# A decoder layer on eight cores: own-token products in plain fp32 and four column groups, attention weights ahead of the value weights, and u|v gathered as one row

## The chip, the cores and the metric

The kernel runs on all 8 cores of one Trainium2 chip. The 256 tokens are split, 32 to a core; no core speaks to another, each computes the keys of all 256 tokens for itself. A core has five engines with queues of their own: TensorE (PE, with its weight loads PEld), VectorE (DVE), ScalarE (ACT), GpSimd (POOL) and SyncE (SP), which issues most transfers. The metric is the device time of one execution on the slowest core, in microseconds (us). A profile shows one core, here core 1.

## The reference, cut to what matters

```python
def reference(x, mem, positions, ...):
    h_n = rmsnorm(h, norm_mix_g)
    q_a, k_a, v_a, q_b, k_b, v_b = split(h_n @ w_in)              # (256, 512) each, 8 heads of 64
    o_a = dilated_window_attention(rope(rms(q_a)), rope(rms(k_a)), v_a)
    o_b = stick_breaking_attention(q_b, k_b, v_b)
    h = h + concat(rmsnorm(o_a), rmsnorm(o_b)) @ w_out
    mem_n = rmsnorm(mem)                                          # 256 memory tokens
    h = h + softmax(rms(rmsnorm(h) @ w_q) @ rms(mem_n @ w_k).T) @ (mem_n @ w_v) @ w_o     # 4 heads of 128
    x_n = rmsnorm(h, norm_ffn_g)
    q = x_n @ w_q_peer                                            # 8 heads, 2 halves of 128
    experts, gates = two_level_top16(q @ sub_keys.T)              # of 128 x 128 experts
    h = h + sum_k gate_k * gelu(x_n . u[expert_k]) * v[expert_k]  # u, v: (16384, 1024)
```

All is fp32. Each token asks for 8 heads x 16 experts, so a core gathers 32 x 128 rows of u and as many of v, 4 KB each.

## The kernel before, in words

**Weights.** All weight matrices are cut into 16 units of 512 columns (Q_B, K_B, ... PEER3), each into two halves a of 128 x 2048 numbers, 1 MB. The list `ORDER` sets in which order the 32 halves come. SP loads them into a ring of 6 places; a place is free when `w_used`, which PE raises after each half, says so.

**Splitting.** PE multiplies in fp32r, a form of fp32 that keeps fewer bits. To keep precision each half is split: ACT copies it to a rounded part `w_hi` (L810), and a subtraction makes the rest, `ring_lo`, in the half's place: on POOL for 18 halves (L406), on DVE for 12 (L1074), by the list `DVE_LO`. The tokens are split too (`x_hi`, `x_lo`, `m_hi`, `m_lo` for the memory). A projection of all 256 tokens is then three products for each k (L444 for rows, L464 for K_B's columns). The own tokens stand as 64 columns, 32 hi and 32 lo, in `own`: two products with 512 moving columns for each k (L476, L700), whose two halves of rows are joined by a product with a 0/1 matrix (L495, L499). Only PEER3 is multiplied unsplit (L489).

**Stages**, as PE's program has them: K_B, Q_B, K_A; the scores of attention B (stick-breaking); Q_A; the values V_B and V_A of all tokens; attention A (dilated); K_MEM; the output projection OUT0 and OUT1; V_MEM with the memory's attention in between; O_MEM; PEER0 and PEER1. The norms and the rotary turn of k_a and q_a are on DVE (`norm_and_turn`, L1174 to L1192).

**Choice and gathers.** Lanes hold 32 tokens x 4 heads, in two halves of heads. DVE takes the best 16 of each list (L1330 and on) and of their sums. POOL gathers, for each of 32 columns j, the u rows (first) and v rows (later) of 128 experts, 0.5 MB each, in the order of `GATHERS` (L423), into 20 places of 128 x 1024, 12 of them in the weight ring, free when all weights are used. DVE forms the dots with u (L1423), ACT the gelu (L1025), DVE spreads the result into `k_memt` (L1433), and PE adds up the v rows with it, two products of 512 columns for each j (L759). The second half of the choice runs after the first group of four dots (`BETWEEN`).

The lines below are the functions that the change touches.

## Time and profile before

| | us |
|---|---|
| median of 3 runs | 323.93 |
| lowest, highest | 321.68, 325.92 |
| span of the profiled execution, core 1 (slowest) | 321.0 |
| spans of the other cores | 308.9 to 318.7 |
| TensorE clock granted, mean, core 1 | 0.883 of full |

The profiled execution's own time is its span, 321.0, with what lies around the instructions of a core; the median of the runs is 2.9 above that span. The span runs from a core's first instruction to its last. Busy times of engines overlap; a group's idle time is the time its engine stood still just before it, with the releaser that ended most of it. A plain fp32 product shows as two records in the trace, an fp32r one as a single record.

### The profile page before, as it was taken

The page shows a single profiled execution, that of the slowest core. Times are in us where ns is not written, and L with a number is a line of the kernel's source. Part 1 is how long each engine was busy: PE and PEld are TensorE (multiplying, and loading weights), DVE is VectorE, ACT ScalarE, POOL GpSimd, SP SyncE. Part 2 cuts the span into 40 slices and gives each one's busy share as a digit, 9 for nine tenths or more (in the row PEclk, how much of TensorE's full clock was granted, in tenths as well). Part 3 has the DMA queues.
Part 4 walks back from the last instruction along what each step waited for, and adds up shares of the span by engine and source line. Part 5 has one row for each costly group of instructions (what it writes and reads, how often), then busy time and mean ns, then how long its engine had stood idle before and what let it go on. Part 6 is the DMA issues. An engine that isn't in the chain of part 4 may idle for free.

```text
span 321.0 us, 2817 instructions; the slowest of 8 cores (308.9 to 321.0 us)
## 1 busy us (share of the span) xinstructions
PE 231.1 (72%) x950; PEld 142.5 (44%) x950; DVE 199.0 (62%) x446; ACT 109.3 (34%) x180; POOL 162.7 (51%) x96
## 2 busy tenths in 40 slices
PE   5199998997029779968949999576401996555666
PEld 5199776675028667654847673171000221110111
DVE  0386958989993824798963558463398954333432
ACT  2476679392053544526632442141002000000000
POOL 2055508529555419391653256577105777778100
PEclk9769999999657979995975999957955899999999
DMA  6899997836600308995630684999933999999970
GB/s 114 247 338 320 344 338 259 251 132 200 176 0 2 131 5 270 304 300 201 231 132 0 247 277 129 297 329 328 330 159 112 280 311 328 320 323 326 330 274 29
DMA packets 15550, 72.40 MB, mean 226 GB/s; under 512 B 1904, under 2 KB 2160, under 8 KB 11312
## 3 DMA queue, kind: packets, MB, share of 16 engines
q1 hardware_dynamic: 6032, 38.61, 37.6%
q0 software_dynamic: 9216, 33.56, 32.0%
q10 hardware_dynamic: 288, 0.07, 0.2%
q8 instruction: 7, 0.11, 0.1%
q14 instruction: 7, 0.06, 0.1%
HBM read 72.09 MB, written 0.13 MB: 225 GB/s over the span
## 4 chain that ended last, share of the span: by engine, by line
DVE 36%; PE 24%; DMA 14%; POOL 8%; ACT 6%; issue 5%; another core or an unknown queue 4%; SPq 3%; POOLq 0%; DVEq 0%; ACTq 0%
DMA room<-weights 8%; POOL room L423 8%; PE ps L759 7%; PE ps L444 6%; DMA room<-v_rows,expert_i 6%; DVE ring_lo L1074 5%; PE ps L476 4%; ACT w_hi L810 3%; DVE stage L1187 3%; DVE room L1423 3%; DVE junk L1374 2%; SPq L355 2%; DVE turned L1273 2%; DVE stage L1180 2%
## 5 line engine op out<-in xcount | busy, mean ns | idle before, releaser
L406 POOL TENSOR_TENSOR ring_lo<-room,w_hi 128x2048 fp32r<-128x2048 f32 x18 | 87.9, 4888 | 86.3 <-ACT w_hi L810 71.0
L759 PE MATMUL ps<-room,k_memt 128*32 128x512 f32 x128 | 60.8, 619 | 41.4 <-DVE k_memt L1433 18.9
L1423 DVE SCALAR_TENSOR_TENSOR room<-room,mem_rows 128x1024 f32<-128x1024 f32 x32 | 38.6, 1233 | 32.1 <-DMA room<-u_rows,expert_i 19.9
L810 ACT ACTIVATE w_hi<-room 128x2048 fp32r<-128x2048 f32 x29 | 55.1, 1909 | 9.7 <-DMA room<-weights 8.7
L759 PEld LDWEIGHTS ps<-room,k_memt 128*32 128x32 f32 x128 | 13.3, 113 | 88.3 <-issue 68.5
L423 POOL DMA_INDIRECT room<-u_rows,expert_i x32 | 33.0, 1032 | 28.2 <-DVE room L1423 17.6
L1074 DVE TENSOR_TENSOR ring_lo<-room,w_hi 128x2048 fp32r<-128x2048 f32 x12 | 35.9, 3002 | 13.0 <-ACT w_hi L810 13.0
L423 POOL DMA_INDIRECT room<-v_rows,expert_i x32 | 34.6, 1080 | 8.6 <-issue 8.1
L476 PE MATMUL ps<-w_hi,own 128*64 128x512 f32 x64 | 27.0, 422 | 3.9 <-DVE own L1095 3.8
L1025 ACT ACTIVATE acts<-dots 128x4 f32<-128x4 f32 (+1 forms) x9 | 1.8, 205 | 72.8 <-issue 48.8
L476 PE MATMUL ps<-ring_lo,own 128*64 128x512 f32 x64 | 26.6, 415 | 0.0
L444 PE MATMUL ps<-w_hi,x_hi 128*128 128x512 f32 x48 | 20.2, 420 | 2.7 <-POOL ring_lo L406 2.1
L444 PE MATMUL ps<-ring_lo,x_hi 128*128 128x512 f32 x48 | 19.4, 404 | 0.0
L444 PE MATMUL ps<-w_hi,x_lo 128*128 128x512 f32 x48 | 19.2, 401 | 0.0
L476 PEld LDWEIGHTS ps<-w_hi,own 128*64 128x64 f32 x64 | 9.1, 143 | 11.6 <-DVE own L1095 4.2
L444 PE MATMUL ps<-w_hi,m_hi 128*128 128x512 f32 x32 | 13.7, 428 | 0.0
L444 PE MATMUL ps<-ring_lo,m_hi 128*128 128x512 f32 x32 | 12.9, 403 | 0.0
L444 PE MATMUL ps<-w_hi,m_lo 128*128 128x512 f32 x32 | 12.8, 400 | 0.0
L1047 DVE TENSOR_SCALAR shifted<-mean_of 128x1 f32<-128x1 f32 (+4 forms) x7 | 1.1, 162 | 17.8 <-ACT root_of L777 17.7
L476 PEld LDWEIGHTS ps<-ring_lo,own 128*64 128x64 f32 x64 | 9.2, 144 | 5.9 <-issue 1.0
L444 PEld LDWEIGHTS ps<-w_hi,x_hi 128*128 128x128 f32 x48 | 9.4, 196 | 5.5 <-issue 3.6
L525 PE MATMUL ps<-ident 128*128 128x128 f32 x50 | 10.3, 381 | 1.6 <-POOL ident L391 1.6
(221 smaller groups left out, 379.4 us busy)
## 6 DMA issues: line engine op xcount, KB each, us to landing
room<-weights SPq DMA_DIRECT2D x32, 1024.0 KB, 8.8
x_rows<-x SPq DMA_DIRECT2D x2, 512.0 KB, 8.7
mem_rows<-mem SPq DMA_DIRECT2D x1, 1024.0 KB, 23.6
stage<-keys SPq DMA_DIRECT2D x1, 1024.0 KB, 8.6
const<-consts SPq DMA_DIRECT2D x1, 619.0 KB, 12.6
x_rows<-x SPq DMA_DIRECT2D x4, 128.0 KB, 7.4
gain_row<-ffn_gain_row SPq DMA_DIRECT2D x1, 512.0 KB, 7.7
room<-u_rows,expert_i POOLq DMA_INDIRECT x32
```

What stands on the lines that cost most here:

```text
L355: sp.dma_start(ring[n % WSLOTS], weights[n]).then_inc(w_loaded[n % WSLOTS], 16)
L406: pool.tensor_tensor(lo_of(n), raw_of(n), hi_of(n).bitcast(F32), ALU.subtract).then_inc(pool_lo_ready, 1)
L423: pool.indirect_dma_start(out=gathered[n % GSLOTS], out_offset=None, in_=(u_rows if table == "u" else v_rows), in_offset=bass.IndirectOffs ...
L444: ins = pe.matmul(bank(b + t), x_[:, 4 * a + k, t * P:(t + 1) * P], w[:, k, :], start=(a == 0 and k == 0 and m == 0), stop=(a == 1 and k = ...
L476: ins = pe.matmul(ps[0:PARTS, b, :], own[:, 4 * a + k].rearrange("p w t -> p (w t)"), w[:, k, :], start=(first and k == 0 and m == 0), sto ...
L525: pe.matmul(ps[:, b, 0:P], ident[:], ident[:], start=True, stop=True)
L759: ins = pe.matmul(ps[0:OWN, 5 + i, :], spread[:, j, :], gathered[n % GSLOTS][:, i * 512:(i + 1) * 512], start=(j == 0), stop=(j == COLS - 1))
L810: act.activation(hi_of(n), raw_of(n), ACT.Copy).then_inc(w_hi_ready, 1)
L1074: dve.tensor_tensor(lo_of(n), raw_of(n), hi_of(n).bitcast(F32), ALU.subtract).then_inc(dve_lo_ready, 1)
L1180: chain(dve.tensor_tensor(heads, heads, hgain[0:np_, w, :].unsqueeze(1).broadcast_to([np_, n, HD]), ALU.mult))
L1187: step.on(dve.tensor_tensor(four[i][:, t], a, b, ALU.mult))
L1423: dve.scalar_tensor_tensor(gathered[n % GSLOTS], gathered[n % GSLOTS], 1.0, x_rep, ALU.mult, ALU.mult, accum_out=dots[:, j:j + 1]).then_in ...
```

## The change

The new program does six things.

- **Plain fp32 for the own tokens.** Only K_B, K_A and K_MEM are split now (`SPLIT`, six halves), hi on ACT, lo on DVE. All other halves are used as loaded. A product of own tokens (`project_own`) has the 32 tokens as stationary operand and 128 moving columns, four such products for each k, one for each quarter of the output's lanes: `ps[c * OWN:(c + 1) * OWN, ...]`. So a unit's 512 columns lie as 128 lanes x 128 columns, and one transpose turns them (`turn_part`).
- **No values.** Instead of V = X W_v and P V, `mix_rows` forms (P X), the attention's weights times the rows of x (32 tokens x 8 heads = 256 columns), and `meet_values` multiplies that by W_v, head by head, in column groups. The same for the memory with 128 columns. For this x stays in SBUF unscaled, and the norm's factors are put into keys, queries and probabilities (`root_row`, `x_root_row`).
- **Ring and order.** 8 places of weights instead of 6; K_MEM moves ahead of V_B, V_A behind half of OUT.
- **u|v in one row.** The host lays u and v side by side (16384 x 2048). POOL gathers 1 MB for each j, 28 times, and the last four in halves, and waits until the gather four before has landed. There are 12 places of 1 MB, 8 in the ring, each free with its own last weights.
- **Experts' products in four groups.** For each j four products of 256 moving columns, one to each quarter of lanes, instead of two of 512.
- Small ones: x is transposed before its norm, the first weights come in two pieces, the head gains and positions come with the other small columns.

The core of the diff:

```diff
 (Q_B, K_B, K_A, Q_A, V_B, V_A, K_MEM, OUT0, OUT1, V_MEM, Q_MEM, O_MEM, PEER0, PEER1, PEER2, PEER3) = range(16)
 ORDER = [(u, a) for u in (K_B, Q_B, K_A, Q_A) for a in range(2)]
-ORDER += [(u, a) for u in (V_B, V_A, K_MEM) for a in range(2)]
-ORDER += [(u, a) for a in (1, 0) for u in (OUT0, OUT1)]
-ORDER += [(V_MEM, 0), (Q_MEM, 0), (Q_MEM, 1), (V_MEM, 1)]
-ORDER += [(u, a) for u in (O_MEM, PEER0, PEER1, PEER2, PEER3) for a in range(2)]
+ORDER += [(K_MEM, 0), (V_B, 0), (V_B, 1), (K_MEM, 1), (OUT0, 1), (OUT1, 1), (V_A, 0), (V_A, 1), (OUT0, 0), (OUT1, 0)]
+ORDER += [(u, a) for u in (Q_MEM, V_MEM, O_MEM, PEER0, PEER1, PEER2, PEER3) for a in range(2)]
 PLACE = {half: n for n, half in enumerate(ORDER)}
 NW = len(ORDER)
 WHALF = 2048
-WSLOTS = 6
-HI_SLOTS = 5
-
-
-SPLIT = range(NW - 2)
-DVE_LO = [1, 3, 4, 7, 8, 17, 18, 21, 23, 25, 27, 29]
-POOL_LO = [n for n in SPLIT if n not in DVE_LO]
+WSLOTS = 8
+HI_SLOTS = 3
+FIRST = WHALF // 2
+
+
+SPLIT = [n for n, (u, _) in enumerate(ORDER) if u in (K_B, K_A, K_MEM)]
...
 SPAN_OF = {j: m for m, (first, last) in enumerate(SPANS) for j in range(first, last)}
-GATHERS = [("u", j) for j in range(GROUP)]
-for j in range(COLS):
-    GATHERS += [("u", j + GROUP)] * (j + GROUP < COLS) + [("v", j)]
-
-GATHERS[-14:] = [("u", 27), ("v", 23), ("u", 28), ("v", 24), ("v", 25), ("u", 29), ("v", 26), ("u", 30), ("v", 27),
-                 ("v", 28), ("u", 31), ("v", 29), ("v", 30), ("v", 31)]
-assert len(set(GATHERS)) == 2 * COLS
+HALVED = 4
+GATHERS = [("uv", j) for j in range(COLS - HALVED)]
+GATHERS += [(table, j) for table in "uv" for j in range(COLS - HALVED, COLS)]
 
 PICKED = [0, 1, 2] + list(range(GROUP, COLS + 1, GROUP))
 
 BETWEEN = 1
-GATHER_AT = {what: n for n, what in enumerate(GATHERS)}
-FIRST_SLOTS = 8
-GSLOTS = FIRST_SLOTS + WSLOTS * 2
+PAIR = 2 * D
+FIRST_SLOTS = 4
+GSLOTS = FIRST_SLOTS + WSLOTS
+IN_FLIGHT = 4
...
+        def landed(engine, table, j):
+
+            if table == "v" and j >= COLS - HALVED:
+                engine.wait_ge(v_half_done[j - (COLS - HALVED)], 16)
+            else:
+                engine.wait_ge(gather_done[j % GSLOTS], 16 * (j // GSLOTS + 1))
...
-            for n in POOL_LO:
-                if n == PLACE[V_B, 1]:
-
-                    pool.wait_ge(loaded_const, 16)
-                    pool.tensor_copy(later_r[:], constant("later")).then_inc(later_ready, 1)
-                if n == PLACE[OUT0, 0]:
-
-                    pool.wait_ge(a_out, 1)
-                    pool.memset(qp_pad, 0.0).then_inc(pads_ready, 1)
-                pool.wait_ge(w_hi_ready, SPLIT.index(n) + 1)
-                pool.tensor_tensor(lo_of(n), raw_of(n), hi_of(n).bitcast(F32), ALU.subtract).then_inc(pool_lo_ready, 1)
-
+            chain(pool.memset(row_of[:], 0.0))
...
             for n, (table, j) in enumerate(GATHERS):
-                if table == "u" and j in PICKED:
-                    pool.wait_ge(experts_ready, PICKED.index(j) + 1)
-                if n == FIRST_SLOTS:
-                    pool.wait_ge(w_used, NW)
-                if n >= GSLOTS:
-                    before, k = GATHERS[n - GSLOTS]
-                    pool.wait_ge(dots_done if before == "u" else v_used, k + 1)
+                place = gathered[j % GSLOTS]
+                if table != "v":
+                    if j in PICKED:
+                        pool.wait_ge(experts_ready, PICKED.index(j) + 1)
+                    if FIRST_SLOTS <= j < GSLOTS:
+                        pool.wait_ge(w_used, NW - WSLOTS + j - FIRST_SLOTS + 1)
+                    if j >= GSLOTS:
+                        pool.wait_ge(v_used, j - GSLOTS + 1)
+                if n >= IN_FLIGHT:
+                    landed(pool, *GATHERS[n - IN_FLIGHT - max(0, n - (COLS - HALVED) + 1) // 2])
+                if table == "uv":
+                    pool.indirect_dma_start(
+                        out=place, out_offset=None, in_=uv_rows,
+                        in_offset=bass.IndirectOffsetOnAxis(
+                            ap=expert_i[:, j // TOPK, j % TOPK:j % TOPK + 1].bitcast(U32), axis=0),
+                    ).then_inc(gather_done[j % GSLOTS], 16)
+                    continue
+                w, i = "uv".index(table), j - (COLS - HALVED)
                 pool.indirect_dma_start(
-                    out=gathered[n % GSLOTS], out_offset=None, in_=(u_rows if table == "u" else v_rows),
-                    in_offset=bass.IndirectOffsetOnAxis(ap=expert_i[:, j // TOPK, j % TOPK:j % TOPK + 1].bitcast(U32), axis=0),
-                ).then_inc(gather_done[n % GSLOTS], 16)
+                    out=place[:, w * D:(w + 1) * D], out_offset=None, in_=halves,
+                    in_offset=bass.IndirectOffsetOnAxis(ap=halved_i[:, w, i:i + 1].bitcast(U32), axis=0),
+                ).then_inc(gather_done[j % GSLOTS] if w == 0 else v_half_done[i], 16)
 
...
+            def project_rows(u, a, b, parts):
 
                 n = PLACE[u, a]
                 hi, lo = parts
-                parts_ready(n)
-                for t in tiles:
-                    for k in range(4):
-                        for m, (x_, w) in enumerate(((hi, hi_of(n)), (hi, lo_of(n)), (lo, hi_of(n)))):
+                pe.wait_ge(w_hi_ready, SPLIT.index(n) + 1)
+                for m, (x_, w) in enumerate(((hi, hi_of(n)), (lo, hi_of(n)), (hi, lo_of(n)))):
+                    if m == 2:
+                        pe.wait_ge(w_lo_ready, SPLIT.index(n) + 1)
+                    for t in range(NT):
+                        for k in range(4):
                             ins = pe.matmul(bank(b + t), x_[:, 4 * a + k, t * P:(t + 1) * P], w[:, k, :],
                                             start=(a == 0 and k == 0 and m == 0), stop=(a == 1 and k == 3 and m == 2))
-                if tiles[-1] == NT - 1:
+                ins.then_inc(w_used, 1)
+
+            def mix_rows(u, q, weighed, mixed_, evicted):
+
+                b = MIX_BANKS[u][q % 2]
+                if q >= 2:
+                    pe.wait_ge(evicted, q - 1)
+                for k in (2 * q, 2 * q + 1):
+                    for s in range(NT):
+                        ins = pe.matmul(ps[:, b, k % 2 * SEQ:][:, 0:SEQ], x_rows[:, s, k * P:(k + 1) * P],
+                                        weighed[s], start=(s == 0), stop=(s == 1))
+                ins.then_inc(mixed_, 1)
+
+            def meet_values(u, px, evicted):
+
+                for a in range(2):
+                    n = PLACE[u, a]
+                    pe.wait_ge(evicted, 2 * (a + 1))
+                    pe.wait_ge(w_loaded[n % WSLOTS], 16 * (n // WSLOTS + 1))
+                    for k in range(4):
+                        for par in range(2):
+                            for c in range(QUADS):
+                                ins = pe.matmul(ps[c * OWN:(c + 1) * OWN, BANK_OF[u], par * HD:(par + 1) * HD],
+                                                px[:, 4 * a + k, px_col(u, c, par):][:, 0:OWN],
+                                                raw_of(n)[:, k, (2 * c + par) * HD:][:, 0:HD],
+                                                start=(a == 0 and k == 0 and par == 0), stop=(a == 1 and k == 3),
+                                                skip_group_check=True)
...
+            def project_own(u, a, b, first, last):
...
+                pe.wait_ge(w_loaded[n % WSLOTS], 16 * (n // WSLOTS + 1))
                 for k in range(4):
-                    for m, w in enumerate((hi_of(n), lo_of(n))):
-                        ins = pe.matmul(ps[0:PARTS, b, :], own[:, 4 * a + k].rearrange("p w t -> p (w t)"), w[:, k, :],
-                                        start=(first and k == 0 and m == 0), stop=(last and k == 3 and m == 1))
+                    for c in range(QUADS):
+                        ins = pe.matmul(ps[c * OWN:(c + 1) * OWN, b, 0:P], turned[:, 4 * a + k, :],
+                                        raw_of(n)[:, k, c * P:(c + 1) * P],
+                                        start=(first and k == 0), stop=(last and k == 3))
...
-                pe.wait_ge(gather_done[n % GSLOTS], 16 * (n // GSLOTS + 1))
-                for i in range(2):
-                    ins = pe.matmul(ps[0:OWN, 5 + i, :], spread[:, j, :],
-                                    gathered[n % GSLOTS][:, i * 512:(i + 1) * 512], start=(j == 0), stop=(j == COLS - 1))
-                    if j == COLS - 1 and i == 0:
-                        ins.then_inc(half_summed, 1)
+                landed(pe, "v", j)
+                for q in range(QUADS):
+                    ins = pe.matmul(ps[q * OWN:(q + 1) * OWN, 5, 0:FQ], spread[:, j, :],
+                                    gathered[j % GSLOTS][:, D + q * FQ:][:, 0:FQ], start=(j == 0), stop=(j == COLS - 1))
                 ins.then_inc(v_used, 1)
```

How it moves the instructions, at three places. First POOL, from its fills on (`row_of` is a 0/1 matrix that lays rows out again; `stage` a scratch area). Before:

```order
L394 MEMSET qm_pad 128x640
L406 TENSOR_TENSOR ring_lo<-room,w_hi 128x2048 x4
L400 CAST later_r<-const 128x512
L406 TENSOR_TENSOR ring_lo<-room,w_hi 128x2048 x7
L404 MEMSET stage 128x2560
L406 TENSOR_TENSOR ring_lo<-room,w_hi 128x2048 x7
L334 TENSOR_TENSOR stage<-stage 128x4
L423 DMA room<-u_rows,expert_i 128x1024 x5
```

With the change:

```order
L403 MEMSET qb_pad 128x256
L403 MEMSET qa_pad 128x256
L404 MEMSET row_of 128x512
L408 COPY row_of<-gain 32x128 x4
L340 TENSOR_TENSOR stage<-stage 128x4
L430 DMA room<-uv_rows,expert_i 128x2048 x28
L437 DMA room<-uv_rows,halved_i 128x1024 x8
```

All 18 subtractions are gone; POOL has its fills, one small sum and 36 gathers, of which the first 28 are twice as wide.

Second PE, where attention B's probabilities meet the values. Before, the rows ahead of L613 are V_A's, those behind it K_MEM's:

```order
L444 MATMUL ps<-w_hi,x_hi 128x512
L444 MATMUL ps<-ring_lo,x_hi 128x512
L444 MATMUL ps<-w_hi,x_lo 128x512
L613 MATMUL ps<-stage,normed 128x64 x8
L444 MATMUL ps<-w_hi,m_hi 128x512
L444 MATMUL ps<-ring_lo,m_hi 128x512
L444 MATMUL ps<-w_hi,m_lo 128x512
```

With the change (L454 is K_MEM, L465 `mix_rows`, L478 `meet_values`, L631 the scores of attention A):

```order
L454 MATMUL ps<-w_hi,m_lo 128x512 x8
L454 MATMUL ps<-ring_lo,m_hi 128x512 x8
L465 MATMUL ps<-stage,x_rows 128x256 x16
L620 MATMUL ps<-ident,stage 128x128 x8
L536 MATMUL ps<-ident,stage 128x128
L478 MATMUL ps<-room 32x64 x64
L631 MATMUL ps<-stage,qa_pad 32x256 x8
L454 MATMUL ps<-w_hi,m_hi 128x512 x8
```

V_A's 48 full products do not come before this place any more, nor anywhere; 16 products of 256 columns and 64 of 64 columns, to quarters of the lanes, stand there.

Third DVE, from the copy of K_B's keys to the norm of k_a. Before:

```order
L1160 TENSOR_SCALAR mem_rows<-mem_rows,root_of 128x1024 x2
L1163 COPY stage<-ps 128x1024
L1074 TENSOR_TENSOR ring_lo<-room,w_hi 128x2048 x2
L1080 SCALAR_TENSOR_TENSOR m_lo<-ps,gain,m_hi 128x128 x8
L1202 SCALAR_TENSOR_TENSOR stage<-ps,stage 128x512
L1203 TENSOR_TENSOR stage<-stage,const 128x512
L1206 TENSOR_TENSOR soft_lo<-stage,soft_hi 128x512
L1174 TENSOR_TENSOR junk<-stage 128x1024
L1175 TENSOR_REDUCE mean_of<-junk 128x16
```

With the change:

```order
L1071 TENSOR_TENSOR ring_lo<-room,w_hi 128x2048
L1162 TENSOR_TENSOR stage<-ps,x_root_row 128x1024
L1071 TENSOR_TENSOR ring_lo<-room,w_hi 128x2048
L1077 SCALAR_TENSOR_TENSOR m_lo<-ps,gain,m_hi 128x128 x8
L1203 SCALAR_TENSOR_TENSOR stage<-ps,stage 128x512
L1204 TENSOR_TENSOR stage<-stage,const 128x512
L1077 SCALAR_TENSOR_TENSOR m_lo<-ps,gain,m_hi 128x128 x8
L1071 TENSOR_TENSOR ring_lo<-room,w_hi 128x2048
L1209 TENSOR_TENSOR stage<-ps,const 128x512
L1175 TENSOR_TENSOR junk<-stage 128x1024
L1176 TENSOR_REDUCE mean_of<-junk 128x16
```

Of the low parts one now stands ahead of the keys' copy, one behind it and one between the soft part and the mask; the low part of `soft` is gone, and the mask (L1211 before, L1209 now) has moved ahead of the norm.

## Rows read from the trace of the kernel before

**Rows 1.** The page: span, busy times, GB/s in 40 slices, DMA queues.

```profile
span 321.0 us, 2817 instructions; the slowest of 8 cores (308.9 to 321.0 us)
...
PE 231.1 (72%) x950; PEld 142.5 (44%) x950; DVE 199.0 (62%) x446; ACT 109.3 (34%) x180; POOL 162.7 (51%) x96
...
GB/s 114 247 338 320 344 338 259 251 132 200 176 0 2 131 5 270 304 300 201 231 132 0 247 277 129 297 329 328 330 159 112 280 311 328 320 323 326 330 274 29
...
q1 hardware_dynamic: 6032, 38.61, 37.6%
q0 software_dynamic: 9216, 33.56, 32.0%
```

**Rows 2.** Timeline: start, us, engine, line, operation; idle before it and releaser in brackets.

```profile
91.42 4.50 POOL L406 TENSOR_TENSOR ring_lo<-room,w_hi 128x2048 fp32r<-128x2048 f32 x1 [6.82 <-ACT w_hi L810]
...
91.46 4.53 DVE L1192 TENSOR_TENSOR stage<-stage 32x64 f32<-32x64 f32 x1
...
191.98 0.50 DVE L1330 MAX8 stage<-ps 128x8 f32<-128x128 f32 x2
...
194.23 1.11 POOL L423 DMA_INDIRECT room<-u_rows,expert_i  x1 [0.39 <-DVE expert_i L1394]
```

**Rows 3.** Windows up to 192 us: stretch, busy time (instructions) of each engine, clock, DMA.

```profile
0.00:192.00 192.00, 151.48 (x759) 119.19 (x760) 131.09 (x190) 97.55 (x144) 94.94 (x31) 0.88 0.63 201
...
0.00:19.00 19.00, 8.98 (x50) 8.56 (x51) 4.75 (x15) 7.73 (x22) 2.93 (x12) 0.80 0.79 201
74.70:96.00 21.30, 7.66 (x32) 5.99 (x32) 20.54 (x29) 4.86 (x6) 14.40 (x3) 0.70 0.51 141
```

**Rows 4.** Chain of waits: start, us, engine, tile and line; stalled and free DVE pieces.

```profile
34.49 4.63 DVE angle L1142
...
75.72 9.79 DVE stage L1187 x8
...
90.67 0.63 DVE stage L1187 x4
...
160.70 4.12 DVE peak L1307
```

**Rows 5.** Windows of the gathers, columns as in rows 3.

```profile
232.00:248.00 16.00, 0.72 (x1) 0.18 (x2) 14.54 (x82) 1.89 (x4) 3.93 (x4) 0.54 0.37 137
248.00:305.00 57.00, 40.61 (x89) 8.85 (x88) 28.13 (x55) 1.23 (x6) 40.55 (x37) 0.98 0.99 318
```

**Rows 6.** Timeline of POOL, and chain of waits, in the gathers.

```profile
243.26 1.68 POOL L423 DMA_INDIRECT room<-u_rows,expert_i  x1 [17.55 <-DVE room L1423]
...
219.56 10.12 another core or an unknown queue
...
312.89 5.32 PE ps L759 x12
```

**Rows 7.** The costliest groups of the page: the low parts that POOL makes.

```profile
L406 POOL TENSOR_TENSOR ring_lo<-room,w_hi 128x2048 fp32r<-128x2048 f32 x18 | 87.9, 4888 | 86.3 <-ACT w_hi L810 71.0
```

**Rows 8.** PE: pieces of the chain, then of its timeline.

```profile
119.14 1.73 PE ps L631 x16
120.87 5.54 PE ps L444 x24
126.41 1.84 PE ps L476 x8
...
168.10 3.25 PE ps L688 x16
...
189.96 2.00 PE ps L730 x16
...
50.00 0.68 PE L554 MATMUL ps<-ident,x_rows 32*128 32x32 f32 x8
...
199.77 4.88 PE L489 MATMUL ps<-room,turned 128*32 128x512 f32 x11
...
200.20 0.11 PEld L489 LDWEIGHTS ps<-room,turned 128*32 128x32 f32 x1 [0.32 <-issue]
```

More of the change, by code:

```diff
@@ L1009, in _ @@
             take_part(PEER2)
[L1010 to L1012 removed]
+            take_part(PEER3)
             take_queries(2)
             take_queries(3)
+            for q in range(QUADS):
+                rows = slice(q * OWN, (q + 1) * OWN)
+                act.activation(h_quarters[rows, :], h[rows, q * FQ:(q + 1) * FQ], ACT.Copy).then_inc(quartered, 1)
             def gates(half):
@@ L1032, in _ @@
                 gelu(m)
+            act.wait_ge(out_ready, 1)
+            for q in range(1, QUADS, 2):
+                act.dma_start(out[:, q * FQ:(q + 1) * FQ], out_rows[q * OWN:(q + 1) * OWN, :]).then_inc(stored, 16)
+            act.wait_ge(stored, 16 * QUADS)
         @block.vector
@@ L1377, in take_experts @@
                     settle()
+                    if last == COLS:
+                        late = expert[:, half, TOPK - HALVED:]
+                        for w in range(2):
+                            step.on(dve.tensor_scalar(halved_i[:, w, :], late, 2.0, float(w), ALU.mult, ALU.add))
+                        settle()
                     dve.tensor_copy(expert_i[:, half, group], expert[:, half, group]).then_inc(experts_ready, 1)
```

921 lines of the change are left out of this document (441 added, 480 removed).

## The prediction

> **What bounds the kernel now.** I read the page first, then the chain of waits, the windows and the timeline. No engine is full: PE is busy 72% of the span, DVE 62%, ACT 34%, POOL 51%, and the GB/s strip has holes near 80 to 110, 160 to 176 and 232 to 248 us [rows 1]. So it is a chain that hops between engines. I cut it at 192 us, where the first scores of the expert choice are ready (DVE's first MAX8 at 191.98, [rows 2]).
>
> Up to 192 us PE is busy 151.5 us and idle 40.5 [rows 3]. The idle time is concentrated: 10.0 us in the first 19, and 13.6 in the stretch 74.7 to 96, where DVE is busy 20.5 of 21.3 us [rows 3]. The chain says what DVE does there: eight products of 128x64 take 9.79 us, while four of 32x64 take 0.63 [rows 4]. The timeline gives the cause: DVE's addition of 32x64 begins at 91.46, 0.04 after a subtraction of POOL (4.50 us), takes 4.53 and ends with it [rows 2]. POOL and DVE shut each other out. Nine places of the chain carry this, from the one at 34.49 (4.63 us for 128x16) to the one at 160.70 (4.12 us for one column) [rows 4], together 43.8 us; at the rates of undisturbed operations of their shapes they would take about 5. Some 39 us are lost.
>
> After 192 us, 129 us follow. 33.56 MB are gathered there by the software queue [rows 1]. In the full stretch 248 to 305 us DMA carries 318 GB/s at 99% share, but 137 from 232 to 248 [rows 5]: POOL sat 17.55 us before its gather at 243.26, since buffers came free only after DVE's dots. DVE itself waited 10.12 us at 219.56 for something the profile calls unknown. At the end PE alone works off the last three gathered blocks, 5.32 us [rows 6].
>
> **Part 1, the split.** Before, 30 halves of weights are split: POOL makes 18 low parts of 4.89 us [rows 7], DVE the other 12. Now six are, all low parts on DVE. POOL's 87.9 us vanish, and the lock-outs with them: the norms of k_a and q_a, 31 us of DVE (65 to 96), shrink to some 12. Most other low parts, on whose late end PE waited, leave the chain too. In their place DVE has six low parts, extra work at the start (x is scaled after the projection, three columns of angles); the splits of K_A and K_MEM stay in the chain. POOL is idle until the gathers.
>
> **Part 2, PE's work up to that point.** I take the 151.5 us apart.
> - The values of three attentions, six halves of 24 matmuls, 5.54 us each [rows 8]: minus 33. Their products with the probabilities, 1.73 twice and 3.25 [rows 8]: minus 6.7.
> - In their place the weights of the attention meet the tokens' rows first: 32 plain fp32 products with 256 moving columns, 16 with 128. Plain fp32 runs as two records of 0.44 us per 512 columns (4.88 for 11) [rows 8]; a 256-column product is 0.44, a 128-column one 0.22. Plus 17.6.
> - Own-token products before: 16 halves of 8 matmuls, 1.84 us each [rows 8]: minus 29.4. Joining the rows of hi and lo by matmul (L495, L499) becomes one turn per unit, about 8 us against 2: minus 6.
> - What stays: 94. To it come 18 halves of 16 small products (h us each) and four halves of 32 still smaller ones (m each).
>
> **The price of h and m** is what the trace of before does not show: no matmul there writes to a column group other than the first. Bounds: all four groups overlapped, 0.88 for each (four k's of one product of 128 columns, 0.22; the same columns for m). One after another at streaming speed, 3.5 for each (32 records of 0.11, 64 of 0.055). At the spacing of the nearest short records, 2.00 us for 16 with 128 moving columns and 1.73 for 16 with 64 [rows 8]: h 4.0, m 6.9. The shortest spacing in the trace is 0.68 us for 8 records, stationaries of 32 rows [rows 8]: less the drain of the last, under 0.07 each, h 2.1, m 4.2. I take h 1.5 and m 2.5, between full overlap and this spacing, since the four products write to different quarters of the output and the loads of 32 columns are already hidden in the rows of 0.44. PE busy is then 94 + 27 + 10 = 131 us.
>
> The Trainium skill (TensorE: Matmul & The Clock Gate, Part 3: Packing small matmuls) has 2.38 times the rate for three column groups at 512 columns; as an estimate, four groups at that share would put h at about 1.1, and the sum 7 us lower. It also says (TensorEngine Tiling, Key Properties) that a change of the tiling mode drains the array, which speaks against this change, as transposes and full-width products stand between the groups some 25 times. No row of before shows either.
>
> **Idle time of PE** falls from 40.5 to 21: at the start 8 (the transposes no longer wait for the norm, which frees 2 us; the first weights bind then), the 13.6 us go to nothing, since DVE's 12 us of norms lie beside 7 us of PE's new products and a half of K_MEM, and 13 remain for the short hand-offs against 17 now: stalls gone, but new ones for the group norms before OUT, 3 us, and the query's norm and the softmax over the memory, about 5. So the scores are ready at 131 + 21 = 152. What is late next is PE itself. DMA has by then to bring the 38.6 MB of the other queue [rows 1], 121 us at 318 GB/s, and eight slots let it run ahead: hidden, with a margin of some 30 us.
>
> **Part 3, the gathers.** 28 of 1 MB and 8 halves, at most four in flight. First issue 2.3 us after the scores as before (191.98 to 194.23, [rows 2]); 33.56 MB at 318 GB/s are 105.5 us. Twelve slots of 1 MB instead of 20 of 0.5: number 12 needs the first column's product, about 27 us after the scores, and is wanted at 32 to 35; number 16 needs the second group, ready at about 50 if DVE's unknown wait of 10 us stays, wanted at 45 to 53. So the queue stays nearly full and the hole of 232 to 248 (9 us of traffic) closes. POOL issues 36 times instead of 64, each beside 3.3 us of transfer: hidden even at twice their present length. The last column needs 4 products of 256 columns, 0.44 to 1.8, an addition and a store: 4.5 after the last landing against 8.1 (312.9 to 321.0, [rows 6]). Sum: 2.3 + 1 for the landing of the first + 105.5 + 4.5 = 113 instead of 129.
>
> **Forecast.** Span 152 + 113 = 265 us. The profiled execution spanned 321.0 [rows 1]; the median of the runs, 323.93, is 2.9 above, so I say 268 us.
>
> **Rivals.**
> 1. The gathers are not kept full: four in flight, the slots, or the wait at 219.56 grown longer leave holes like that of 232 to 248. For it: the second half's experts are chosen only after DVE's first group. Against: 12 MB can be asked for before any product is done. Price 10 to 16: 278 to 284.
> 2. The column groups run one after another at streaming speed, h and m 3.5. Scores at 94 + 63 + 14 + 21 = 192, span 305, time 308: only the end gains, PE's longer work eats what the stalls gave. For it: no row shows overlap.
> 3. Slower than before: the small products also show their weight loads. At the spacing of the short records (h 4.0, m 6.9) scores come at 215 and the time is 331; with a load of 0.11 [rows 8] added to 0.11 and 0.055, h is 7.0, m 10.6, scores at 283, time 399. It decides from about h 4, m 5.5, where 94 + 72 + 22 + 21 passes the 208 that equals today's span. Against: loads of 32 columns are hidden in the rows of 0.44.
> 4. The stalls move: DVE's chain (norms, the low parts ahead of them) keeps PE waiting as from 74.7 to 96. Price 13 to 20 of idle: 281 to 288.
>
> **Chances.** Forecast 0.70 (its own range 250 to 287: h from 0.88 to 2.1, m to 4.2, and 5 us in the gathers), rival 1 0.11, rival 2 0.08, rival 3 0.05, rival 4 0.06. The range of 248 to 302 takes in rivals 1 and 4 and stops short of 2 and 3. Within 2% is 317.5 to 330.4, about what a measurement of this kernel can tell from no change. Faster 0.93: all but rival 3 and a part of 2. Within 2% 0.03, slower 0.04, the rest.
>
> **What would show it.** Right: the own products' records start less than 0.07 us apart on average; DVE's rotary products take 0.2 us each and no small DVE row takes 4; PE is busy near 131 us up to the scores, which come at 145 to 160; then DMA near 318 GB/s without a hole until 4 to 5 us before the end. Wrong if those records stand 0.11 or more apart, if PE's idle time before the scores stays near 40, or if GB/s falls below 250 in a slice of the gathers other than the first and the last.

## The result, and the profile after

The changed kernel takes 237.43 us (median of 4 runs, 234.91 to 238.52) where the kernel before takes 324.3 (4 runs, 321.68 to 325.92). The ratio is 0.732, 95% interval 0.7241 to 0.7399. The forecast was 268, range 248 to 302: right in direction, 31 us too slow, and outside its range. In some executions a part of the cores is granted a lower clock than the rest and the time is longer; where this touches a number below, the range of the runs or the cores that it rests on are named.

The page of the changed kernel: span, busy times, GB/s in 40 slices, DMA queues.

```profile
span 234.8 us, 4276 instructions; the slowest of 8 cores (226.5 to 234.8 us)
...
PE 145.3 (62%) x1710; PEld 109.1 (46%) x1710; DVE 128.5 (55%) x433; ACT 67.4 (29%) x170; POOL 48.2 (21%) x52
...
GB/s 185 279 330 334 326 347 332 350 336 336 288 311 368 332 324 345 335 327 158 290 310 120 289 325 335 325 339 343 329 343 335 336 341 345 345 336 329 334 321 36
...
q1 hardware_dynamic: 6176, 38.61, 50.5%
q0 software_dynamic: 5184, 33.56, 42.5%
q8 instruction: 13, 0.21, 0.4%
```

Against [rows 1] the bytes are the same, and the holes of the GB/s strip are gone but for two, near 107 and 125 us. The timeline of core 1 (start, us, engine, line; in brackets the idle time before and what ended it), at the cut that the prediction made:

```profile
122.24 0.50 DVE L1312 MAX8 stage<-ps 128x8 f32<-128x128 f32 x2 [7.34 <-PE ps L735]
...
124.76 1.12 POOL L430 DMA_INDIRECT room<-uv_rows,expert_i  x1 [0.59 <-DVE expert_i L1381]
```

The windows of the same cut (stretch, busy time of PE, PEld, DVE, ACT, POOL, clock, DMA share, GB/s), core 1:

```profile
0.00:122.20 122.20, 107.77 (x1301) 91.78 (x1301) 61.41 (x175) 54.71 (x132) 2.97 (x15) 0.89 0.96 311
...
126.00:150.00 24.00, 8.46 (x138) 5.03 (x130) 19.34 (x109) 8.64 (x24) 10.17 (x9) 0.59 0.92 294
150.00:190.00 40.00, 10.52 (x96) 4.17 (x96) 24.79 (x86) 2.31 (x6) 15.37 (x13) 0.60 0.99 336
```

The first scores of the experts come at 122.2 us instead of 192.0 [rows 2]; 152 was forecast. From there to the end it is 112.6 us instead of 129; 113 was forecast. So the whole miss lies ahead of the scores. There PE is busy 107.8 us (forecast 131; before 151.5, [rows 3]) and idle 14.4 (forecast 21; before 40.5), and DVE's busy time fell from 131.1 to 61.4.

### The profile page after: what moved, and what is told of

Its sections match the earlier page's. It is cut to its first block, busy times and chain, and to the rows that moved or that the text cites. A ratio compares the mean times of both kernels' runs of the same rounds, so it can differ in the third digit from the quotient of the medians.

```text
span 234.8 us, 4276 instructions; the slowest of 8 cores (226.5 to 234.8 us)
## 1 busy us (share of the span) xinstructions
PE 145.3 (62%) x1710; PEld 109.1 (46%) x1710; DVE 128.5 (55%) x433; ACT 67.4 (29%) x170; POOL 48.2 (21%) x52
## 4 chain that ended last, share of the span: by engine, by line
PE 33%; DMA 28%; DVE 22%; ACT 7%; issue 6%; POOL 1%; SPq 1%; POOLq 0%; DVEq 0%; ACTq 0%
DMA room<-uv_rows,expert_i 20%; PE ps L513 6%; PE ps L525 5%; PE ps L454 5%; PE ps L465 5%; DMA room<-uv_rows,halved_i 5%; DVE room L1410 4%; DMA room<-weights 4%; DVE junk L1356 3%; PE ps L686 2%; PE ps L765 2%; ACT w_hi L832 2%; POOL room L437 1%; DVE ring_lo L1071 1%; PE ps L712 1%
## 5 line engine op out<-in xcount | busy, mean ns | idle before, releaser
L765 PE MATMUL ps<-room,k_memt 128*32 128x256 f32 x256 | 28.9, 619 | 64.3 <-DVE k_memt L1420 60.7
L430 POOL DMA_INDIRECT room<-uv_rows,expert_i x28 | 34.4, 1229 | 48.8 <-DMA room<-uv_rows,expert_i 33.1
L525 PE MATMUL ps<-room,turned 128*32 128x128 f32 x576 | 20.8, 299 | 2.9 <-issue 2.5
L525 PEld LDWEIGHTS ps<-room,turned 128*32 128x32 f32 x576 | 17.7, 120 | 5.0 <-issue 4.1
L1071 DVE TENSOR_TENSOR ring_lo<-room,w_hi 128x2048 fp32r<-128x2048 f32 x6 | 13.7, 2288 | 8.4 <-ACT w_hi L832 8.4
L465 PE MATMUL ps<-stage,x_rows 128*128 128x256 f32 x64 | 16.3, 413 | 1.2 <-ACT room L811 1.2
L465 PEld LDWEIGHTS ps<-stage,x_rows 128*128 128x128 f32 x64 | 12.9, 206 | 4.2 <-ACT room L811 2.0
L437 POOL DMA_INDIRECT room<-uv_rows,halved_i x8 | 10.6, 1328 | 4.4 <-PE ps L765 1.9
L832 ACT ACTIVATE w_hi<-room 128x2048 fp32r<-128x2048 f32 x5 | 9.6, 1913 | 3.5 <-DMA room<-weights 3.4
L811 ACT ACTIVATE room<-ps,gain 128x256 f32<-128x256 f32 x16 | 6.6, 471 | 6.3 <-PE ps L465 6.3
L536 PE MATMUL ps<-ident,parts_sb 128*128 128x128 f32 x9 | 3.0, 361 | 8.6 <-ACT parts_sb L852 8.0
L559 PE MATMUL ps<-ident 128*128 128x128 f32 x40 | 6.8, 331 | 1.7 <-POOL ident L400 1.7
L559 PEld LDWEIGHTS ps<-ident 128*128 128x128 f32 x40 | 6.3, 244 | 1.7 <-POOL ident L400 1.7
L536 PEld LDWEIGHTS ps<-ident,parts_sb 128*128 128x128 f32 x9 | 1.4, 153 | 10.4 <-ACT parts_sb L852 9.0
(209 smaller groups left out, 257.3 us busy)
## 6 DMA issues: line engine op xcount, KB each, us to landing
stage<-keys SPq DMA_DIRECT2D x1, 1024.0 KB, 14.4
const<-consts SPq DMA_DIRECT2D x1, 619.0 KB, 25.3
```

What stands on the lines that cost most here:

```text
L430: pool.indirect_dma_start(out=place, out_offset=None, in_=uv_rows, in_offset=bass.IndirectOffsetOnAxis(ap=expert_i[:, j // TOPK, j % TOPK: ...
L437: pool.indirect_dma_start(out=place[:, w * D:(w + 1) * D], out_offset=None, in_=halves, in_offset=bass.IndirectOffsetOnAxis(ap=halved_i[:, ...
L465: ins = pe.matmul(ps[:, b, k % 2 * SEQ:][:, 0:SEQ], x_rows[:, s, k * P:(k + 1) * P], weighed[s], start=(s == 0), stop=(s == 1))
L525: ins = pe.matmul(ps[c * OWN:(c + 1) * OWN, b, 0:P], turned[:, 4 * a + k, :], raw_of(n)[:, k, c * P:(c + 1) * P], start=(first and k == 0) ...
L559: pe.matmul(ps[:, b, 0:P], ident[:], ident[:], start=True, stop=True)
L765: ins = pe.matmul(ps[q * OWN:(q + 1) * OWN, 5, 0:FQ], spread[:, j, :], gathered[j % GSLOTS][:, D + q * FQ:][:, 0:FQ], start=(j == 0), stop ...
```

## The experiments

Twelve runs were made, on three chips. The changed kernel itself ran again on the chip of the last four (the idle products, the values put back, the thinned weights), and is the yardstick for all. On the three chips the kernel before took 323.9, 324.2 and 323.8 us, so differences between chips of more than 2 us can be read; smaller ones are near the spread of a kernel's runs.

> The changed kernel unchanged, on the same chip as the three that follow, so that small differences can be read: 235 to 239.

It took 237.0 us (6 runs, 236.16 to 237.66).

### Do the four column groups overlap?

```diff
-ins = pe.matmul(ps[c * OWN:(c + 1) * OWN, b, 0:P], turned[:, 4 * a + k, :], ...
+ins = pe.matmul(ps[0:OWN, b, c * P:(c + 1) * P], turned[:, 4 * a + k, :], ...
```

and the same for the products of V_MEM and O_MEM (the edit is written out here; a zeroing of the bank that DVE reads the scores from was added). With two groups, `c % 2` picks the group and `c // 2` the columns.

> The changed kernel, but the four products of own tokens for each k all write to lanes 0 to 31, side by side in the bank (18 halves; what is read from the other lanes is then not the reference's). Same number of products, columns and loads. Theory A (the four column groups work at the same time, which is why a half takes 1.0 to 1.2 us): a half rises to about 3.5 us at full clock, 18 x 2.4 = +43 us of PE, time 270 to 285. Theory B (the small products are cheap in themselves, overlap is not needed): within 3 us of 237. The rival 2 of the prediction priced this case at 3.5 a half.

> As the run before, but two column groups instead of one or four. Theory A: a half takes 1.8 to 2.0 us, 18 x 0.7 = +13 us, time 248 to 253, PE-bound up to the expert scores. Theory B: within 3 us of 237.

One group: 273.2 us in the shortest of 4 runs, its cores at a mean clock of 0.82 to 0.86; in the others, 292.6 to 294.2, most or all cores were at 0.75 to 0.77. Two groups: 245.1 (5 runs, 244.6 to 246.1). The same 64 records (the two halves of Q_B, full clock) stand in the chain of waits (start, us, engine, tile and line) of the kernel with four groups, with two, and with one:

```profile
26.05 1.88 PE ps L525 x64
```

```profile
24.44 3.62 PE ps L525 x64
```

```profile
25.90 7.11 PE ps L525 x64
```

7.11, 3.62, 1.88: each doubling of the groups nearly halves the time; four groups are 3.8 times one. Theory A holds and B falls (273.2 lies in its range of 270 to 285). A half takes 3.56 us in one group, which is the 3.5 of rival 2, and 0.94 in four, near the 0.88 of full overlap. The Trainium skill (TensorE: Matmul & The Clock Gate, Part 3: Packing small matmuls) has 2.38 times for three groups, and the trace agrees with the trend, 0.79 of the ideal there and 0.95 here. On the drain at a change of the tiling mode, which the prediction took from the Trainium skill (TensorEngine Tiling, Key Properties), these 64 records say nothing, as no other product stands between them. The changes themselves can be seen on the timeline of the changed kernel, core 1, where full-width products (L465) stand between two kinds in column groups:

```profile
72.36 2.31 PE L525 MATMUL ps<-room,turned 128*32 128x128 f32 x64
74.60 8.69 PE L465 MATMUL ps<-stage,x_rows 128*128 128x256 f32 x32
83.22 2.31 PE L478 MATMUL ps<-room 128*32 128x64 f32 x128
```

Each kind begins 0.07 us before the modelled end of the one ahead of it. Two full-width kinds in a row begin up to 0.17 before it (L536 at 86.56, behind L654's 85.46 and 1.27), which leaves about 0.1 us for a change, by estimate; what some 25 of them cost in all was not measured.

In time, two groups cost 8 us and not 13. PE's work grew as forecast: in the mean of the eight cores it is busy 117.1 us up to the scores, against 105.0 in the changed kernel. But it is idle 11.2 us instead of 16.1: the second of two pauses that are told of below is gone on every core.

### What the subtractions on POOL cost

Twice, from both sides. Into the changed kernel, on scratch that nobody waits for:

```diff
+            many = ones[:].unsqueeze(1).broadcast_to([P, 13, P])
+            for n in range(18):
+                pool.wait_ge(w_used, n + 1)
+                chain(pool.tensor_tensor(spare[:].rearrange("p (a b) -> p a b", a=13), many, many, ALU.subtract))
```

> The changed kernel with 18 subtractions of 128x1664 put back on POOL (about 4 us each, reading and writing scratch that nobody waits for), one after each of the first 18 halves of weights used. Theory L (a subtraction on POOL and small DVE operations with two SBUF inputs shut each other out, and this stretched the DVE chain before): DVE rows of 0.2 us grow to 2 to 4 us again, those on the chain cost +10 to +30 us, time 247 to 267. Rival (the stalls of before came from waits on the low parts, not from POOL being busy): within 3 us of 237.

It took 266.8 us (4 runs, 264.2 to 268.6): +30 us, at the upper end of theory L. Nothing waits for these operations, and still rows of its timeline read:

```profile
53.09 14.86 POOL L415 TENSOR_TENSOR spare<-ones 128x1664 f32<-128x1664 f32 x4 [6.17 <-PE ps L460]
56.14 5.10 DVE L1077 TENSOR_TENSOR ring_lo<-room,w_hi 128x2048 fp32r<-128x2048 f32 x1 [3.17 <-ACT w_hi L838]
```

The low part on DVE takes 5.10 where it has a mean of 2.29 in the changed kernel, and DVE is busy 160.3 us instead of 128.5. The Trainium skill (SBUF — State Buffer, section SBUF: two separate sides) tells of a shared port pair that one of the two engines holds for its whole instruction when a DVE operation with two SBUF inputs meets a GpSimd one that reads SBUF; both traces agree, above (5.10 against 2.29) and before the change (4.53 beside a subtraction, [rows 2]).

And out of the kernel before:

```diff
                 pool.wait_ge(w_hi_ready, SPLIT.index(n) + 1)
-                pool.tensor_tensor(lo_of(n), raw_of(n), hi_of(n).bitcast(F32), ALU.subtract).then_inc(pool_lo_ready, 1)
...
         def lo_of(n):
+            if n in POOL_LO:
+                return hi_of(n)
```

> The kernel before, without the 18 subtractions on POOL: for these halves PE multiplies by the high part a second time in the place of the low part (same number and shape of products, the low parts' precision is lost). All else as before. Theory L (POOL's subtractions shut DVE out, 39 us over nine places of the chain, of which PE's 40.5 us of idle up to 192 us hold the part that counts): PE's idle falls by 15 to 25 us, time 299 to 309. If the stalls only covered other waits: 318 to 324. If all 39 us came back: 285.

It took 292.3 us against 324.2 for the kernel before on the same chip (6 runs, 289.8 to 299.1), -32 us, but its longest cores (0 and 1, 290 us) had a clock of 0.83 to 0.84, where the kernel before has 0.88. Cores 4 to 7, at 0.92 to 0.95, span 260.6 to 268.8 us against 308.9 to 311.9 for the same cores before: 40 to 49 us less. On those cores more came back than theory L had, and more than the 39 us (285) of the last case. The windows of core 6 up to its first scores (columns as above), before and without the subtractions:

```profile
0.00:189.56 189.56, 153.28 (x759) 120.98 (x759) 133.16 (x189) 97.66 (x144) 95.06 (x31) 0.88 0.64 204
```

```profile
0.00:142.56 142.56, 138.77 (x759) 111.57 (x760) 84.03 (x190) 97.40 (x144) 6.66 (x13) 0.99 0.80 271
```

The same 759 records of PE: idle time falls from 36.3 to 3.8 us, and busy time falls too, by 14.5, as the granted clock is 0.99 instead of 0.88; so too on cores 4, 5 and 7, by 13 to 16 us at 0.95 to 0.98. DVE's busy time falls by 49. On this core the scores come 47 us earlier with one line taken away. Of that a part is also that PE no longer waits for those low parts themselves; that was not taken apart.

### What else sets the time to the scores

> The changed kernel, but mix_rows leaves out the second 128 tokens (32 of 64 records, 8 us of PE). Theory P (PE's work sets when the expert scores are ready, 122.2 us): 8 us of PE go, time 227 to 230. Theory D (the stream of weights, 38.6 MB at 335 GB/s = 115 us, is the bound now, DMA share 0.96 up to the scores): no more than 3 us gained, 234 to 237, and the scores stay at 119 or later.

```diff
-                    for s in range(NT):
+                    for s in range(1):
```

The product that is left starts and stops its sum by itself. 235.1 us (4 runs, 234.6 to 238.5), about 2 us less. By the number theory D, but the trace says something else. The first mixing of core 3, in the changed kernel and here:

```profile
50.77 3.61 PE L465 MATMUL ps<-stage,x_rows 128*128 128x256 f32 x16
54.66 1.99 PE L465 MATMUL ps<-stage,x_rows 128*128 128x256 f32 x8 [0.27 <-ACT room L811]
```

```profile
50.61 1.89 PE L465 MATMUL ps<-stage,x_rows 128*128 128x256 f32 x8
54.50 1.24 PE L465 MATMUL ps<-stage,x_rows 128*128 128x256 f32 x4 [2.00 <-ACT room L811]
```

Half the products, and the third group begins at 54.50 instead of 54.66: ACT's copies out of the two banks pace this stage. The windows of core 3 up to its first scores, in the changed kernel and here, show a second thing:

```profile
0.00:118.02 118.02, 102.24 (x1301) 86.99 (x1302) 61.35 (x175) 54.65 (x132) 2.97 (x15) 0.96 0.97 323
```

```profile
0.00:119.53 119.53, 104.62 (x1269) 88.48 (x1270) 61.22 (x175) 54.48 (x132) 2.97 (x15) 0.86 0.99 322
```

32 records fewer, and PE is busy 2.4 us longer, at a clock of 0.86 instead of 0.96. The clock falls in the stage itself: from 50 to 60 us PE is busy 6.3 us instead of 8.8 on this core, and the clock is 0.77 instead of 1.00. By core, PE's busy time changes by -4.8 to +2.6 us; in the mean of the eight it falls by 0.7 us (104.3 to 103.6) and not by 8, with the clock at 0.86 instead of 0.94. Most of what was taken out came back as a lower clock for the rest. So theory P's sum was wrong, and the run does not tell what the weights' stream would do.

> The changed kernel with 6 places of weights instead of 8 (and so 10 places for the gathers). Theory D (the stream of weights binds up to the scores, DMA share 0.96, and only the depth of the ring keeps it going while PE waits): scores 3 to 10 us later, time 240 to 248. Theory P (PE binds, the weights come early enough in any case): 236 to 239.

```diff
-WSLOTS = 8
+WSLOTS = 6
```

(The gathers' wait for a place in the ring was fitted to it.) 238.8 us (238.5 to 239.5): +1.8, within theory P. The scores do not come later either: 117.1 to 123.4 us on the eight cores, against 119.5 to 122.9. The two places more are worth next to nothing.

> The changed kernel with 144 more fp32r products of 512 columns, 36 behind each of the four halves of K_A and K_MEM (they add repeated terms to the keys): as many as the change took away with the values of three attentions. The prediction priced them at 0.23 us each from rows at full clock, 33 us; the rows of before by line give 61.3 us for 240, that is 38 us at the clock it had. Theory P (all of it stands in the way of the scores): +33 to +38, time 270 to 275. Rival (idle time of PE, 14 us up to the scores, takes up a part): +20 to +30.

```diff
+                for i in range(36):
+                    t, k = i % NT, i // NT % 4
+                    ins = pe.matmul(bank(b + t), hi[:, 4 * a + k, t * P:(t + 1) * P], hi_of(n)[:, k, :], start=False, ...
```

265.5 us (263.9 to 266.7): +28.5, under theory P and in the rival's range. Core 0 up to its first scores, in the changed kernel on that chip and with the values back:

```profile
0.00:121.21 121.21, 106.45 (x1301) 90.63 (x1302) 61.40 (x175) 54.59 (x132) 2.99 (x15) 0.93 0.97 313
```

```profile
0.00:151.50 151.50, 136.30 (x1445) 116.20 (x1446) 61.26 (x175) 54.70 (x132) 2.98 (x15) 0.94 0.82 250
```

PE is busy 29.9 us longer here, 30.2 in the mean of the cores: 0.21 us a product, so the products were cheaper than either price. The scores come 30.3 us later on core 0 and 28.2 in the mean. Idle time took up only 2 us, by which two pauses of PE grew shorter.

Those pauses are the next run's matter. In the changed kernel PE stands still twice in the middle of an own-token half, with no wait in the program there (timeline, core 1 of the run on the last chip; in brackets the idle time before):

```profile
88.14 2.99 PE L525 MATMUL ps<-room,turned 128*32 128x128 f32 x51 [2.64 <-issue]
118.28 2.44 PE L525 MATMUL ps<-room,turned 128*32 128x128 f32 x51 [2.69 <-issue]
```

So it does on all eight cores, the first time for 2.4 to 3.2 us and the second for 0.7 to 2.7, each time with 51 of 64 records to go. In the run with half the mixing, which has 16 products or 32 records less ahead of it, 19 are to go, 32 further on:

```profile
85.99 0.98 PE L525 MATMUL ps<-room,turned 128*32 128x128 f32 x19 [1.44 <-issue]
```

So the pause hangs on the number of instructions passed. The page of the profile shows 13 transfers of a queue called instruction, 0.21 MB, 16 KB each. Theory F took it that they come late when the DMA queues are full.

> The changed kernel, but the last 12 halves of weights load only a quarter of their columns (the rest of the place keeps older weights), so that 9.4 MB less are moved from about 60 to 120 us. Theory F (the pauses of PE of 1.7 to 3.2 us after the 13th record of an own-token half, at about 84 and 114 us, are its instructions being fetched behind a full DMA queue): both pauses fall under 0.5 us and the scores come 3 to 5 us earlier, 232 to 234. Theory D (the stream of weights binds up to the scores): more than 5 us earlier. Rival (the pauses are PE's own): they stay, 236 to 239.

```diff
+                    part = slice(0, FIRST // 2 if n >= 20 else WHALF)
-                    sp.dma_start(ring[n % WSLOTS], weights[n]).then_inc(w_loaded[n % WSLOTS], 16)
+                    sp.dma_start(ring[n % WSLOTS][:, part], weights[n][:, part]).then_inc(w_loaded[n % WSLOTS], 16)
```

232.1 us (231.0 to 232.9), 4.9 less. DMA moves 123 to 147 GB/s from 80 to 100 us, by core, and 60 from 100 to 118. The second pause is gone on all eight cores. The first is gone on two, and 0.17, 0.44, 0.72 and 1.26 us long on four (cores 5, 3, 0 and 2). On cores 4 and 6 it stays, with 2.63 and 2.36 us. First core 3, its pause and its scores, then core 4's pause and the window in which it lies:

```profile
86.95 1.72 PE L526 MATMUL ps<-room,turned 128*32 128x128 f32 x51 [0.44 <-issue]
...
116.31 0.50 DVE L1313 MAX8 stage<-ps 128x8 f32<-128x128 f32 x2 [5.17 <-PE ps L736]
```

```profile
86.59 2.09 PE L526 MATMUL ps<-room,turned 128*32 128x128 f32 x51 [2.63 <-issue]
```

```profile
84.00:85.00 1.00, 0.00 (x0) 0.00 (x0) 0.91 (x4) 0.00 (x0) 0.00 (x0) 1.00 0.98 373
```

On cores 4 and 6 the thinning came too late: from 84 to 85 us, as the pause begins, DMA still moves 373 and 342 GB/s, against 147 to 238 on the six others. So a long pause goes with a full queue. By its words theory F had both pauses under 0.5 us, and that missed on four cores at the first. The scores come 4.8 us earlier in the mean (116.2 instead of 121.0), of which the pauses hold 3.7; the rest, and so a small part for theory D, stays open. That the engine waits for its instructions is argued from the count and from the 16 KB transfers; no row shows the fetch itself. The Trainium skill (Runtime: NRT & Kernel Launch, Instruction fetch mechanics) has instructions refilled in 16 KiB blocks at a cost that is "mostly hidden"; the 16 KB agree with the page, and if the pauses are these refills, their cost shows here with up to 3.2 us, where short products run behind a full queue.

### The clock between 87 and 102 us

PE has little to do there, and the granted clock of core 1 falls to 0.50 from 98 to 104 us, just ahead of the mixing of the memory rows.

```diff
+            pe.wait_ge(mk_ready, 1)
+            keep_warm(3, 7)
...
+            keep_warm(6, 7)
             pe.wait_ge(m_exp, 1)
...
+            keep_warm(3, 7)
             pe.wait_ge(m_probs_t, 1)
```

and 3 and 2 more at two other waits; `keep_warm(n, b)` is n products of the identity into bank b, which the changed kernel has elsewhere.

> The changed kernel with 17 more 128x128 products that nobody reads, put where PE waits between the output projection and the mixing of the memory rows (87 to 102 us). There the granted clock falls to 0.5 of full, and the 16 mixing products take 5.9 us instead of 3.5. Theory C (the clock follows how busy PE is, and the low clock lies on the path to the scores): the mixing takes 3.5 to 4.5 us, time 2 to 4 us less than the changed kernel on the same chip. Rival 1: the clock does not follow, or the extra products themselves cost what they bring, -0.5 to +2 us.

232.7 us (6 runs, 230.9 to 233.8) against 237.0 on the same chip; ratios to the kernel before 0.7217 (0.7184 to 0.725) and 0.7334 (0.7306 to 0.7362). The mixing on the timeline of core 1, in the changed kernel and with the added products:

```profile
100.77 6.06 PE L686 MATMUL ps<-mprobs_t,mem_rows 128*128 128x128 f32 x32 [0.70 <-DVE mprobs_t L1296]
```

```profile
100.20 3.84 PE L691 MATMUL ps<-mprobs_t,mem_rows 128*128 128x128 f32 x32
```

and the window of the latter behind it:

```profile
102.00:118.00 16.00, 15.22 (x326) 12.93 (x328) 4.91 (x21) 2.19 (x9) 0.20 (x1) 1.00 0.98 331
```

6.06 us become 3.84, the clock is 1.00 from 102 to 118 us instead of 0.84 from 102 to 122, and the first scores of core 1 come at 115.9 instead of 122.9. The clock did follow the added work, and the mixing takes what theory C said; the gain of 4.3 us is a little above its 2 to 4. But not all of it is the clock's. The stretch of own-token products that the second pause cut in two, 77 records and 51, now reads:

```profile
110.41 3.70 PE L525 MATMUL ps<-room,turned 128*32 128x128 f32 x128
```

The 34 records more have moved the count, and the second pause is gone on all eight cores. In their mean the scores come 5.4 us earlier (121.0 to 115.6); the mixing holds 2.5 of that (6.4 to 3.8) and the lost pause 1.8. A run that adds as many instructions and leaves the clock alone was not made. Of the kernels that leave nothing out it is the fastest, 1.6% under the changed one by these ratios.

### The gathers

> The changed kernel, but u and v lie in two tables again and each column j is gathered by two transfers of 0.5 MB (64 transfers, rows of 4 KB instead of 8), both into the same place of 1 MB, u's and v's of four columns in flight, and both awaited before the dots. Theory S (the longer rows carry more, 335 against the 318 GB/s of the kernel before): 33.56 MB take 105.5 instead of 100 us, time 241 to 244. Theory H (the gathers gained only by having no holes, the size of a row does not matter): 236 to 239. If POOL's issues bind (64 of 1.2 us, or longer beside DVE): above 247.

The edit: `u_rows` and `v_rows` as two inputs, two `indirect_dma_start` for each j, both adding to `gather_done`, which is awaited at twice the count. 244.9 us in the shortest of 4 runs, 8 more, just above theory S; in the others, 251.7 to 257.3, one to four cores end 6 us or more behind the rest, and they were not profiled. So none of the three cases is shown. The windows of the shortest run of 175 to 190 us and of the rest, core 0, and then POOL's row on its timeline in the first of them:

```profile
175.00:190.00 15.00, 8.22 (x80) 3.35 (x84) 14.08 (x29) 0.61 (x3) 8.22 (x6) 0.55 0.67 200
190.00:236.00 46.00, 12.98 (x128) 4.74 (x119) 20.77 (x42) 1.02 (x5) 30.66 (x27) 0.57 0.99 327
```

```profile
180.26 1.16 POOL L429 DMA_INDIRECT room<-u_rows,expert_i  x1 [6.46 <-PE ps L759]
```

Scores come at 120.8, so the tail is 122.3 us against 112.6. Full, the queue moves 327 GB/s, against 336 with the rows of 8 KB and 318 before [rows 5]: 3 us of 100. The rest of the 10 is the hole of 175 to 190, where a place came free late. So gathering u and v together is worth some 8 us; of that 3 by the rate, the rest by fewer and earlier issues, which stays argued only. What the longer runs lose beyond that is open.

> The changed kernel without the wait that keeps four gathers in flight: POOL issues as soon as a place is free. Theory 1 (four of 1 MB keep the queue full): 236 to 239. Theory 2 (the pauses of 0.6 us between groups of four cost traffic): 233 to 235. Theory 3 (the limit is needed, since many gathers in flight share the rate and the first columns land late, while DVE's dots wait for them): 240 to 246.

```diff
-IN_FLIGHT = 4
+IN_FLIGHT = 99
```

238.2 us (236.7 to 238.9): no difference, theory 1.

The order of the weights, the transposes ahead of the norm and the experts' products in four groups were not tried by themselves.

## Why the prediction was wrong, step by step

- **The cut and the lock-outs** were read rightly. The runs with POOL's subtractions put back (+30) and taken out (-40 to -49 on cores 4 to 7) show the mechanism from both sides. Its size was too small, though: "some 39 us are lost" was DVE's loss on the chain, and it was let into the sum only as idle time of PE. The run without them shows PE's same 759 records 14.5 us shorter, since the clock no longer falls in the stalls, and 3.8 us of idle time. The prediction held 21 of idle, 8 at the start and 13 for "the short hand-offs"; 14.4 were measured, 4.8 of them in the first 19 us, and 2.5 in the two pauses (1.66 and 0.84 in the chain of core 1), which nobody had forecast.
- **The failed step is Part 2.** Its sum was 94 + 27 + 10 = 131, measured 107.8. "I take h 1.5 and m 2.5": by the lines' windows of the changed kernel the 18 halves take 16.35 + 2.31 + 2.31 = 21.0 us, h 1.17 at the mixed clock, and the four of L478 take 4.30, m 1.08. That is 25.3 us for 37, 11.7 too much. The value was put between full overlap and the spacing of records that did not overlap; the truth was near the lower end, 0.94 at full clock against 0.88.
- **What "stays: 94"** was 82.5. The terms for what goes were taken from rows of the chain at full clock and multiplied. The windows of before, asked for L444 and for L476, show what these lines took in all:

```profile
0.00:192.00 192.00, 61.27 (x240) 0.88 0.63 201
```

```profile
0.00:192.00 192.00, 29.94 (x112) 0.88 0.63 201
```

  L444 has 23.23 us left in the changed kernel (as L454), so 38.0 went and not 33; the own products went with 29.94 and 5.24 (L700), 35.2 and not 29.4; the products with the probabilities with 7.2 and not 6.7. Against that the new mixing takes 22.1 us and not 17.6. The idle products that PE runs in its waits (L525 before, L559 now) took 3.6 less (10.35 and 6.79), and the transposes of x and the memory 0.5 less (5.19 and 4.71); neither was in the sum. Together 10.9 of the 11.5; the rest lies in small lines. In the new place, 144 products of this kind cost 28.5 us of time, so the 33 at full clock was nearer for what they would cost there; they were dearer before because the clock was lower.
- **The idle time** gives the last 6.6 us: 11.7 + 11.5 + 6.6 = 29.8, and 152 - 122.2 = 29.8.
- **The norms** of k_a and q_a were forecast at 12 us, with 0.2 for a rotary product. DVE does them from 48.8 to 60.0, and the chain holds them up to 57.4; eight rotary products of 128x64, which took 9.79 us before [rows 4], read:

```profile
55.04 1.18 DVE stage L1188 x8
```

- **The weights' stream** was "hidden, with a margin of some 30 us". It was hidden, but at 0.96 of the DMA's time up to the scores, since these came earlier; part of its price came in through the pauses of PE, which went with a full queue.
- **Part 3** came out at 112.6 for 113, its terms less exactly: the first issue 2.5 us behind the scores (2.3); the gathers until 229.3, at 294 GB/s in their first 24 us and 336 then (318 throughout); the end 5.5 us (4.5). The errors cancel, so that this part came within 0.4 us is luck.
- **The rivals.** Column groups in series (rival 2) is excluded by the runs at one and two groups; one group for the own products costs 273 us (293 at the lower clock), under the 308 of that rival, which had the values' products in series too. Exposed weight loads (rival 3) did not show. No hole below 250 GB/s stands in the gathers behind their first slices (rival 1). The stalls did not move to DVE (rival 4).
- **The range.** Its low end of 248 took h and m down to 0.88, but no error at all for the 94 and none below 21 for the idle time. Both were sums over a whole trace, both could err to either side, and 10% off the 94 alone would have brought its low end to 239.

## What to carry to other kernels

Price what a change removes by the busy time of the whole line in its own stretch (windows by line), not by one row of it times a count: the clock differs, here by a seventh. A stall costs twice where the clock follows the work; count the busy time behind it too. And work taken out of a stage that waits for another engine can come back as a lower clock. When products write to separate quarters of the output, start from full overlap and argue down, and give the term "all the rest" a width of its own in the range.

## What the runs showed that was not expected

- PE's pauses of 0.7 to 3.2 us after a fixed count of short instructions, behind a full DMA queue; the second gone on all cores with the queue thinned to 60 GB/s.
- 17 idle products in the waits of a 15 us stretch brought 4.3 us, more than any change of ring depth or of gathers in flight; in part by the clock, in part since such a pause is gone with them.
- Half of the mixing's products left out brought 2 us: ACT paced the stage, and the clock fell.
- A subtraction on POOL that nobody waits for costs the kernel 1.7 us each (30 for 18).
